# Second layer's head normalisation takes in the set-up of its sliding-window attention, and the normalisation of both layers runs in another order

### What does this kernel compute?

```python
def rms_norm(x, g):
    xf = x.astype(jnp.float32)
    y = xf * lax.rsqrt(jnp.mean(xf * xf, axis=-1, keepdims=True) + EPS)
    return (y * g.astype(jnp.float32)).astype(x.dtype)

def swa_inputs(xn, w_in, q_gain, k_gain):
    b, t, _ = xn.shape
    q, k, v = jnp.split(xn @ w_in, [C_HEADS * HEAD_DIM, (C_HEADS + C_KV) * HEAD_DIM], axis=-1)
    q = rms_norm(q.reshape(b, t, C_KV, C_REP, HEAD_DIM), q_gain)
    k = rms_norm(k.reshape(b, t, C_KV, HEAD_DIM), k_gain)
    return q, k, v.reshape(b, t, C_KV, HEAD_DIM)

def swa_attend(q, q_pos, k, v, k_pos, sinks, tab):
    dist = q_pos[:, :, None] - k_pos[:, None, :]
    mask = (dist >= 0) & (dist < WIN_C) & (k_pos[:, None, :] >= 0)
    bias = jnp.transpose(tab[rel_bucket(dist)], (3, 4, 0, 1, 2))
    s = jnp.einsum('bnqgrd,bnkgd->bgrnqk', q, k).astype(jnp.float32) * (HEAD_DIM ** -0.5) + bias
    s = jnp.where(mask, s, -jnp.inf)
    sink = sinks.astype(jnp.float32).reshape(C_KV, C_REP)[:, :, None, None, None]
    m = jnp.maximum(jnp.max(s, axis=-1, keepdims=True), sink)
    e = jnp.exp(s - m)
    p = e / (jnp.sum(e, axis=-1, keepdims=True) + jnp.exp(sink - m))
    return jnp.einsum('bgrnqk,bnkgd->bnqgrd', p.astype(v.dtype), v)
```

### What does the change do?

In layer 1 `stage_rows_keys` is no longer called. A new class `SwaStart` puts its work, and the first work of the attention, on the engines inside `stage_head_norms`: SyncE issues the bias table's loads; TensorE transposes the values first and the last 128 and the 8 sample columns of the keys at the end; VectorE copies the values straight to the attention's buffer; GpSimd makes the mask, adds it to the table (one instruction for the 16 heads) and computes the low parts of the keys and of the first queries; ScalarE computes their high parts, and ends with an Exp on one column. The attention's tiles are allocated ahead of the normalisation (`AttendTiles`), and the normalisation's own tiles lie where the attention's output will be (`Room`). `stage_attend` in layer 1 then starts without that work. In both layers the order of the normalisation changes: the reciprocal of the next group stands ahead of the fourth tile of a group, its low part ahead of the seventh (the fourth of a group of four has both), the root after the third square, and the high part after the fifth. In layer 1 the key tile is the first of its group, not the last. Of layer 0 nothing else changes but the order in which tiles are allocated.

```diff
-def stage_head_norms(k, groups, gain_col):
-
-
-
+def stage_head_norms(k, groups, gain_col, alloc=None, rows=None):
 
 
     nc = k.nc
     most = max(len(tiles) for tiles in groups)
-    rows = 2 * most
+    rows_n = 2 * most
     jobs = [(g, n) for g, tiles in enumerate(groups) for n in range(len(tiles))]
     first = [jobs.index((g, 0)) for g in range(len(groups))]
     last = [first[g] + len(groups[g]) for g in range(len(groups))]
     width = [tiles[0][0].shape[-1] for tiles in groups]
     with ExitStack() as st:
-        sel = k.sb(st, "head_select", [P, most, rows])
-        rep0 = k.sb(st, "head_repeat", [rows, most, 2, HD])
-        rep = k.sb(st, "head_repeat_r", [rows, most, 2, HD], F32R)
-        sq = k.sb(st, "hsq", [P, 4, 512])
-        root = k.sb(st, "hroot", [rows, 2, 512])
-        hi = k.sb(st, "hroot_hi", [rows, 2, 512], F32R)
-        lo = k.sb(st, "hroot_lo", [rows, 2, 512], F32R)
-        gain = k.sb(st, "hgain", [P, 1])
+        alloc = alloc or (lambda name, shape, dt=F32: k.sb(st, name, shape, dt))
+        sel = alloc("head_select", [P, most, rows_n])
+        rep0 = alloc("head_repeat", [rows_n, most, 2, HD])
+        rep = alloc("head_repeat_r", [rows_n, most, 2, HD], F32R)
+        sq = alloc("hsq", [P, 4, 512])
+        root = alloc("hroot", [rows_n, 2, 512])
+        hi = alloc("hroot_hi", [rows_n, 2, 512], F32R)
+        lo = alloc("hroot_lo", [rows_n, 2, 512], F32R)
+        gain = alloc("hgain", [P, 1])
         s_zero, s_sel, s_rep0, s_rep, s_gain = (k.sem(x) for x in (
             "select_zeroed", "select_made", "repeat_made", "repeat_ready", "gain_scaled"))
         s_sq, s_sum, s_root, s_rec, s_hi, s_lo, s_out, s_done = (k.sem(x) for x in (
                 for half in range(2):
                     part = sel[half * HD:(half + 1) * HD, :, :]
                     pool.affine_select(out=part, in_=part, compare_op=ALU.not_equal, fill=1.0, base=-half,
-                                       pattern=[[-2, most], [1, rows]], channel_multiplier=0).then_inc(s_sel, 1)
+                                       pattern=[[-2, most], [1, rows_n]], channel_multiplier=0).then_inc(s_sel, 1)
                 pool.affine_select(out=rep0[:, :, :, :], in_=rep0[:, :, :, :], compare_op=ALU.not_equal, fill=1.0, base=0,
                                    pattern=[[-2, most], [-1, 2], [0, HD]], channel_multiplier=1).then_inc(s_rep0, 1)
+                if rows:
+                    pool.wait_ge(s_sel, 2)
+                    pool.wait_ge(s_rep0, 1)
+                    rows.gpsimd(pool)
+
+            @block.sync
+            def _(sp):
+                if rows:
+                    rows.sync(sp)
 
             @block.scalar
             def _(act):
                     if j >= 4:
                         act.wait_ge(s_sum, j - 3)
                     act.activation(sq[:, j % 4, 0:width[g]], groups[g][n][0], ACT.Square).then_inc(s_sq, 1)
-                    if g and n == min(3, len(groups[g]) - 1):
+                    if g and n == min(2, len(groups[g]) - 1):
                         roots(g - 1)
-                    if g and n == len(groups[g]) - 1:
+                    if g and n == min(4, len(groups[g]) - 1):
                         high(g - 1)
-                    if g == 0 and n == 0:
+                    if g == 0 and n == len(groups[g]) - 1:
                         act.wait_ge(s_rep0, 1)
                         act.copy(rep[:, :, :, :], rep0[:, :, :, :]).then_inc(s_rep, 1)
+                    if rows and g == 2 and n == 6:
+                        rows.keys_high(act, s_done, first, 0)
                 roots(len(groups) - 1)
+                if rows:
+                    rows.queries_high(act, s_done, last)
                 high(len(groups) - 1)
+                if rows:
+                    rows.keys_high(act, s_done, first, 1)
+                    rows.keys_high(act, s_done, first, 2)
+                    rows.scalar_last(act)
 
             @block.tensor
             def _(pe):
+                if rows:
+                    rows.values_transposed(pe)
                 pe.wait_ge(s_sel, 2)
 
                 def sums(g):
 
                 for g in range(len(groups)):
                     sums(g)
+                    if g == 1 and rows:
+                        rows.banks_free(pe)
                     if g:
                         spread(g - 1)
                 spread(len(groups) - 1)
+                if rows:
+                    rows.keys_transposed(pe, s_done, first)
 
             @block.vector
             def _(dve):
                 dve.tensor_scalar(gain[:, :], k.cols[:, gain_col:gain_col + 1], -HD ** -0.5, None, ALU.mult).then_inc(s_gain, 1)
                 dve.wait_ge(s_gain, 1)
-                for g, tiles in enumerate(groups):
-                    nr, w = 2 * len(tiles), width[g]
-                    r = root[0:nr, g % 2, 0:w]
+
+                def inverse(g):
+                    r = root[0:2 * len(groups[g]), g % 2, 0:width[g]]
                     dve.wait_ge(s_root, g + 1)
                     dve.reciprocal(r, r).then_inc(s_rec, 1)
+
+                def low(g):
+                    nr, w = 2 * len(groups[g]), width[g]
                     dve.wait_ge(s_hi, g + 1)
-                    dve.tensor_tensor(lo[0:nr, g % 2, 0:w], r, hi[0:nr, g % 2, 0:w].bitcast(F32), ALU.subtract).then_inc(s_lo, 1)
+                    dve.tensor_tensor(lo[0:nr, g % 2, 0:w], root[0:nr, g % 2, 0:w], hi[0:nr, g % 2, 0:w].bitcast(F32),
+                                      ALU.subtract).then_inc(s_lo, 1)
+
+                if rows:
+                    rows.vector_first(dve)
+                inverse(0)
+                low(0)
+                for g, tiles in enumerate(groups):
+                    w = width[g]
                     for n, (t, col) in enumerate(tiles):
+                        if n == min(3, len(tiles) - 1) and g + 1 < len(groups):
+                            inverse(g + 1)
+                        if n == min(6, len(tiles) - 1) and g + 1 < len(groups):
+                            low(g + 1)
                         j = first[g] + n
                         factor = gain[:, 0:1] if col is None else k.cols[:, col:col + 1]
                         dve.wait_ge(s_out, j + 1)
                 compress.vector(dve)
 
 
...
+class SwaStart:
+
+
+    def __init__(self, k, a, qT, kvT, keys, last_rows, stok):
+        self.k, self.a, self.qT, self.kvT, self.keys, self.last_rows, self.stok = k, a, qT, kvT, keys, last_rows, stok
+        (self.s_zero, self.s_mask, self.s_sink, self.s_vtr, self.s_rows, self.s_ktr, self.s_khi, self.s_qhi,
+         self.s_table, self.s_klo) = (
+            k.sem(x) for x in ("far_zeroed", "far_mask", "sink_difference", "values_transposed", "values_copied",
+                               "keys_transposed", "keys_high", "first_queries_high", "near_table", "keys_low"))
+
+    def key_cols(self, c):
+        return slice(c * CH, min(T, (c + 1) * CH))
+
+    def sync(self, sp):
+        for h in range(CHD):
+            src = bass.AP(self.k.d_toep.tensor, h * P * 384 + P - 1, [[383, P], [1, 2 * P]])
+            sp.dma_start(self.a.btab[:, h, :], src).then_inc(self.a.s_btab, 16)
+
+    def gpsimd(self, pool):
+        a, far = self.a, self.a.farmask[:, 0:P]
+        pool.memset(a.vbuf[:, :, :, :, HD:a.VW], 1.0)
+        pool.memset(far, 0.0).then_inc(self.s_zero, 1)
+        pool.wait_ge(self.s_zero, 1)
+        pool.affine_select(out=far, in_=far, compare_op=ALU.is_gt, fill=-NEG, base=0, pattern=[[1, P]],
+                           channel_multiplier=-1).then_inc(self.s_mask, 1)
+        pool.wait_ge(self.s_mask, 1)
+        pool.wait_ge(a.s_btab, 16 * CHD)
+        near = a.btab[:, :, 0:P]
+        pool.tensor_tensor(near, near, bc(far, [[0, CHD], [1, P]]), ALU.add).then_inc(self.s_table, 1)
+        pool.wait_ge(self.s_table, 1)
+        self.keys_low(pool, 0)
+        pool.wait_ge(self.s_qhi, 3)
+        for odd in range(2):
+            rows = slice(odd * HD, (odd + 1) * HD)
+            high = (a.qh[HD:P, :, :] if odd else a.qs[0:HD, 0, 0::2, :]).bitcast(F32)
+            pool.tensor_tensor(a.qs[HD:P, 0, odd::2, :], self.qT[rows, :, 0:P], high, ALU.subtract).then_inc(a.s_q, 1)
+            pool.wait_ge(a.s_q, odd + 1)
+        self.keys_low(pool, 1)
+        self.keys_low(pool, 2)
+
+    def keys_low(self, pool, c):
+        cols, src, dst = self.key_cols(c), self.kvT[:, 0, :], self.keys
+        pool.wait_ge(self.s_khi, 4 * c + 4)
+        for g in range(G):
+            rows = slice(g * HD, (g + 1) * HD)
+            for half in range(2):
+                pool.tensor_tensor(dst.lo[half * HD:(half + 1) * HD, g, cols], src[rows, cols],
+                                   dst.hi[rows, g, cols].bitcast(F32), ALU.subtract).then_inc(self.s_klo, 1)
+                pool.wait_ge(self.s_klo, 4 * c + 2 * g + half + 1)
+
+    def keys_high(self, act, s_done, first, c):
+        cols = self.key_cols(c)
+        act.wait_ge(s_done, first[c] + 1)
+        for g in range(G):
```

(184 more changed lines are left out.)

29 lines of the change are left out of this document (19 added, 10 removed).

### What did one profiled run look like?

The page is one execution under the profiler, slowest core; times in us unless marked ns, Lnnn a source line. Parts: engine busy times, 40 slices in busy tenths (PEclk is TensorE's granted clock), DMA queues, the critical chain, the costliest instruction groups (busy, mean ns, idle before and its releaser), DMA issues. The chain is left out here.

```text
span 3217.2 us, 51208 instructions
## 1 busy us (share of the span) xinstructions
PE 2944.1 (92%) x19708; PEld 2823.1 (88%) x19708; DVE 1447.3 (45%) x3278; ACT 944.7 (29%) x1687; POOL 729.0 (23%) x518
## 2 busy tenths in 40 slices
PE   7988996659999799999999999959789999999998
PEld 6987886448997599999999999938689999999998
DVE  4517773447775434432432533157634441441441
ACT  4213444235553222211111222047532110210211
POOL 1124452002111132222222223112132222221221
PEclk9998998758999799999999999969889999999999
DMA  6223552032002511111111111010021111111112
GB/s 173 81 86 112 159 160 61 1 73 106 1 2 79 206 48 40 46 52 46 40 48 51 43 45 49 28 41 1 14 57 40 52 46 46 46 43 49 46 48 73
DMA packets 270118, 195.94 MB, mean 61 GB/s; under 512 B 56388, under 2 KB 260286, under 8 KB 263407
## 3 DMA queue, kind: packets, MB, share of 16 engines
q1 hardware_dynamic: 262859, 143.19, 15.6%
q0 software_dynamic: 6912, 50.33, 4.4%
q10 hardware_dynamic: 184, 0.20, 0.0%
HBM read 176.64 MB, written 24.42 MB: 62 GB/s over the span
## 5 line engine op out<-in xcount | busy, mean ns | idle before, releaser
L578 PE MATMUL ps<-xf_hi,w_hi 128*128 128x344 f32 x2352 | 756.7, 322 | 9.9 <-POOL w_lo L569 9.9
L580 PE MATMUL ps<-xf_hi,w_lo 128*128 128x344 f32 x2352 | 753.2, 320 | 0.0
L579 PE MATMUL ps<-xf_lo,w_hi 128*128 128x344 f32 x2352 | 752.6, 320 | 0.0
L569 POOL TENSOR_TENSOR w_lo<-w_raw,w_hi 128x1024 fp32r<-128x1024 f32 (+1 forms) x162 | 384.9, 2376 | 1467.6 <-ACT w_hi L565 1467.6
L578 PEld LDWEIGHTS ps<-xf_hi,w_hi 128*128 128x128 f32 x2352 | 443.6, 189 | 11.3 <-issue 11.2
L579 PEld LDWEIGHTS ps<-xf_lo,w_hi 128*128 128x128 f32 x2352 | 443.4, 189 | 0.7 <-issue 0.7
L580 PEld LDWEIGHTS ps<-xf_hi,w_lo 128*128 128x128 f32 x2352 | 443.4, 189 | 0.0
L578 PE MATMUL ps<-hid_hi,w_hi 128*128 128x344 f32 x1056 | 339.5, 321 | 0.0
L580 PE MATMUL ps<-hid_hi,w_lo 128*128 128x344 f32 x1056 | 337.7, 320 | 0.0
L579 PE MATMUL ps<-hid_lo,w_hi 128*128 128x344 f32 x1056 | 336.9, 319 | 0.0
L565 ACT CAST w_hi<-w_raw 128x1024 fp32r<-128x1024 f32 (+1 forms) x162 | 165.6, 1022 | 385.7 <-PE ps L580 384.0
(11 more groups left out here) (552 smaller groups left out, 5348.5 us busy)
## 6 DMA issues: line engine op xcount, KB each, us to landing
w_raw<-in_ffn_w_up_dram SPq DMA_DIRECT2D x44, 512.0 KB, 3.7
w_raw<-in_ffn_w_gate_dram SPq DMA_DIRECT2D x44, 512.0 KB
w_raw<-in_ffn_w_down_dram SPq DMA_DIRECT2D x32, 448.0 KB, 3.6
w_raw<-in_ffn_w_down_dram SPq DMA_DIRECT2D x16, 512.0 KB, 3.7
w_raw<-in_a_w_in_dram SPq DMA_DIRECT2D x14, 512.0 KB, 4.0
w_raw<-in_c_w_in_dram SPq DMA_DIRECT2D x10, 512.0 KB, 4.0
residual<-hT SPq DMA_DIRECT2D x1, 4128.0 KB
hT<-residual SPq DMA_DIRECT2D x1, 4128.0 KB, 17.1
```

Of the source, the lines that this page charges most:

```text
L569: pool.tensor_tensor(self.parts.lo[:, slot, 0:kt, :], self.raw[:, slot, 0:kt, :], self.parts.hi[:, slot, 0:kt, :].bitcast(F32), ALU.subtra ...
L578: pe.matmul(psum, w_hi, x_hi, start=(a == 0), stop=False)
L579: pe.matmul(psum, w_hi, x_lo, start=False, stop=False)
L580: ins = pe.matmul(psum, w_lo, x_hi, start=False, stop=(a == kt - 1))
```

### How fast was the old version?

| what | value |
|---|---|
| time, median of 3 | 3223.76 us (3221.58 to 3223.9) |
| profiled execution: time, span | 3219.02 us, 3217.2 us |
| mean granted TensorE clock | 0.939 of full |
| busy over the span: PE, DVE, ACT, POOL | 92%, 45%, 29%, 23% |
| stretch 2098 to 2130 us (most of layer 1's head normalisation): PE, DVE, ACT, POOL busy | 26.6, 20.3, 13.9, 0.0 us; clock 0.82 |
| stretch 2130 to 2145 us (its end, rows and keys): the same | 5.4, 8.9, 6.2, 1.1 us; clock 0.50 |
| stretch 2145 to 2170 us (the attention's start) | 10.6, 9.7, 11.8, 6.7 us; clock 0.50 |
| stretch 2170 to 2320 us (the attention) | 129.8, 118.3, 101.5, 33.0 us; clock 0.94 |

### Faster or slower?

Faster: a run takes 0.59% less time than it did.

| what | before | after |
|---|---|---|
| time, median | 3223.83 us (3221.58 to 3227.28, 4 runs) | 3205.78 us (3205.38 to 3207.11, 4 runs) |
| ratio | | 0.9941, 95% interval 0.9927 to 0.9955 |
| traced execution: time, span | 3219.02, 3217.2 us | 3207.11, 3205.3 us |

The account below looks back on a forecast made before the run. Bound: a chain of dependent steps between blocks, no full engine. Layer 1's 23 us (9 for an earlier block end, 14 for the attention's start) and layer 0's 2 us sum to 25 us, giving 3199 us, range 3191 to 3206.

Parts of the forecast that it names:

- The block's end: Layer 1, before the attention: the block ends near 2135 us, 9 us earlier than before.
- GpSimd's tail: Layer 1, end of the normalisation: eight key pieces and the queries on GpSimd after about 2123.5 us, about 11 us.
- The attention's start: Layer 1: first exponential about 2 us after the block's end instead of 16.25, 14 us more gained.
- the two terms: Layer 1: block ending 9 us earlier and first exponential 14 us sooner after it, 23 us together.
- Inside the normalisation: Layer 1: the 2.28 us reciprocal leaves the path, an earlier high part starves TensorE by about 1 us; nothing counted.
- counter-case: Layer 1: GpSimd, slowed beside busy VectorE, ends its 14 pieces 35 us later, giving 3234 us; chance of slower 0.03.
- Layer 0: Layer 0's normalisation: the last reciprocal of 3.33 us hides under the group before, gaining 2 us.
- The sum: Whole kernel: 23 us in layer 1 and 2 us in layer 0, 25 us, to 3199 us.
- the last one: Rest of the kernel: the attention's 128 tasks keep their pace and all stages behind move up; no separate size.

Follow-up runs that it names:

- the trace that had run alike up to there: The changed kernel with layer 0's normalisation put back in its old order, layer 1 as changed: 3200.41 us, ratio 0.9933 to the kernel before.

### Why was the prediction right, and where it was off?

The main cause of the measured gain is that the set-up of layer 1's attention (bias table, mask, first queries, keys and values) runs inside the head normalisation. With that move and the normalisation in its old order in both layers (only layer 1's key tile still first), the kernel took 3204.1 us against 3223.8 before, and the whole change 3204.0 on that chip, each uncertain by 4 to 5 us. The new order without the move took 3221.1 us, a ratio of 0.9989 (0.9977 to 1.0001).

**What bounded the stretch.** The prediction saw no full engine there, but a chain of dependent steps between blocks. That held: from the start of layer 1's normalisation to the attention's first exponential it took 67.6 us before and 45.2 and 46.1 in two traces of the change, while the shares of busy time stayed at 92, 45, 29 and 23%.

**The block's end.** Forecast: GpSimd's tail of 11 us begins 31 us after the normalisation's start and ends the block 9 us sooner than before. Measured: it begins 30.7 us after the start and is 12.7 us long (2131.59 to 2144.34), since a key piece takes 0.97 us in the row and not the 0.8 scaled from 2.34 us for three times the width. The attention started 43.9 us into the stretch, against 51.4 before: 7.5 us sooner. The Trainium skill, "GPSIMD Engine Reference", section "Engine selection", puts GpSimd at about half of VectorE's pace for two inputs; the rows agree, 2.34 us against 1.22 for 64x1024.

**The attention's start.** Forecast 2 us from block start to first exponential instead of 16.25, 14 us less. Measured 1.3 us, 15 less. Most of what was taken away is the wait for the table's DMA: with the table's loads and the mask's addition put back there, VectorE waited 9.2 us for it and then spent 3.3 on the addition, the first exponential came 13.6 us after the block's start, and the kernel took 3213.0 us. Together the two terms were forecast at 23 us and measured 22.4 and 21.5.

**Inside the normalisation.** The prediction counted nothing in layer 1, on the reasoning that hiding the reciprocal would gain something and that TensorE would be starved for 1 us by the earlier high part. In sum nothing shows either (45.7 us with the old order beside 45.2 and 46.1 with the new one), but one part was not seen. GpSimd's addition of the mask (4.52 us, 128x2048) ran into VectorE's first low part, which then took 3.19 us where it had taken 0.50. With the addition made to wait for the low part it took 0.51 us again, and the stretch was 41.8 us against 44.4 in the trace that had run alike up to there: 1.1 us of direct delay, and 1.5 us that go with TensorE's clock, which fell to half for a few microseconds in the one trace and not in the other. Whether the delay brings the clock down is not shown: with the new order and no set-up inside, it fell at the same place without any delay. With the old order the low part came just behind GpSimd's addition and took 0.50 us, so the collision may be what keeps the new order from gaining in layer 1. The prediction had named a collision of GpSimd with a busy VectorE as its counter-case, but with GpSimd as the one slowed and at 35 us; it was VectorE, and 2.6.

**Layer 0.** Forecast 2 us. The stage fell from 44.8 us to 42.1 to 42.3 in four traces of the new order; in a fifth, where the clock stood at its half level for 10 us in the middle of the stage instead of about 3, it took 45.1 and the gain was gone.

**The sum.** The touched stretches lost 25 us in the trace of the change and 24 in its second one, as forecast. The time fell by 18 (14.5 to 23.5), to 3205.8 us where 3199 was forecast. That is 0.2 us inside the upper end of the forecast range (3206), so that the total came out within it is partly luck. The step that missed is the last one, that all the rest would move up and keep its pace. In layer 0's attention, whose instructions are the same, TensorE's clock rose at 745 us before and at 768 in the first trace of the change, which cost 8.3 us. In a second execution of the same kernel it rose at 745, and that one took 3197.9 us, 21.1 below the traced one before (3219.0); what lacks to 24 there is in stretches that the change does not touch (2.4 us ahead of layer 0's normalisation, 1.3 behind the attention's first exponential, 0.8 won back between). So a late rise is no fixed part of the change. Nor does it explain the median: the other three executions beside the first trace had a mean clock of 0.940 to 0.942 against its 0.939, and took 3205.4 to 3206.1 us too. What stays open is whether the new order in layer 0 makes a late rise likelier. The half level before it lasted 65 us in all three traces with the old order there, and 65, 65, 75, 75 and 89 us in five with the new; three long ones placed at random among eight traces would all fall on these five in 10 cases of 56, so this does not decide it. The kernel with the old order in layer 0 alone had a median of 3200.4 us, too uncertain (8 us to either side) to tell. It is also open where the 7 us lie that lack in the median, and how much of them is scatter of before, whose runs lay between 3217 and 3234 us on one chip.

### What carries over to other kernels?

Where a stage starts with waits that depend on none of its neighbour's results (a table's DMA, masks, constants, a function's table load), put them on the idle engines of the stage before: here 16 us at a block's start became 1.3, and the busy shares gave no hint of it. Look at what the moved work stands beside, since a long two-input GpSimd instruction can hold up a short two-input one of VectorE that is on the path; here a wait that set it behind that instruction cost nothing that the trace shows. And if a change is worth 0.6% of a kernel, compare the stretches it touches from their own first instruction, because unchanged ones moved by up to 8 us between two executions of one kernel.

### What did the hardware show?

- VectorE's subtraction of two SBUF operands (18x344) took 3.19, 3.41 and 3.80 us whenever it came up during GpSimd's addition of 128x2048, and ended 0.36 to 0.37 us behind it; beside shorter GpSimd instructions it took 0.55 to 1.11, and alone 0.50. The multiplications that have one operand in PSUM were not slowed beside GpSimd's subtractions (4.35 us for eight in the last group, against 4.59 before, without GpSimd). The Trainium skill, "GPSIMD Engine Reference", section "Specifications", has the two engines share their SBUF interfaces, with contention for VectorE instructions with two SBUF inputs; the trace agrees, and shows VectorE held until GpSimd's instruction had ended.
- In layer 0's attention the granted clock stood at its half level for 65 us in five traces, 75 in two and 89 in one, with TensorE busy for 15.00 of 15 us in the windows before the rise. The 65 and the 89 us stand in two executions of one kernel. What decided it no run here shows.
